# Opening an eight-core layer kernel with head 0's prefix projections instead of a separate gate stage

## The edit

The gate stage is gone. The program opens with head 0's 14 prefix tiles. Each tile is loaded once, squared on ScalarE, scaled by the norm's gain on GpSimd and split; TensorE takes both the gate products (128 columns wide, one tile at a time) and the key and value products from the same halves. Tile 0 is done in four blocks of 128 columns, one for each unit of weights. The products go to SBUF as float32 (`kv0`). Once the gates are known, 14 `upd` jobs scale and split them from there and update the state, one behind each `ft` job of a run of 26. The steps on the own tokens' norm lie between the prefix tiles. The diff, cut to its core:

```diff
...
@@ -57,43 +57,46 @@
 def plan():
 
 
-    jobs = [("own",), ("gate", 0), ("own_root",), ("gate", 1), ("gate", 2), ("gate", 3), ("own_split",)]
-    jobs += [("gate", q) for q in range(4, PT // 2)]
-    jobs += [("gate_last",)]
-
     def ft(*name):
         return ("ft",) + name
 
-
-    settle = {0: ["gate_values"], 1: ["gate_logs"], 3: ["gate_sums", "gate_scan"], 4: ["gate_max"], 5: ["gate_spread"]}
+    jobs = []
+    own = {1: ("own",), 2: ("own_root",), 3: ("own_split",), 5: ("own_gates",), 7: ("own_rows",), 9: ("own_scan",)}
+    for i in range(PT):
+        jobs.append(("pre", 0, i))
+        if i in own:
+            jobs.append(own[i])
+    jobs += [("gate_last",), ("gate_std",)]
+
+
+    settle = {0: ["gate_values"], 1: ["gate_logs"], 3: ["gate_sums", "gate_scan"], 4: ["gate_max"], 5: ["gate_spread"], 6: ["own_peaks"],
+              7: ["own_exponents"], 8: ["own_decays"], 10: ["own_columns"]}
     start = [ft(k, 0) for k in "cxbs"] + [ft("q", 0, e) for e in range(2)]
-    jobs.append(("gate_std",))
+    start += [ft(k, 0, e) for k in "kvoz" for e in range(2)] + [ft(k, j) for j in (1, 2, 3) for k in "cxbs"]
     for n, job in enumerate(start):
         jobs.append(job)
         jobs += [(step,) for step in settle.get(n, ())]
-        if 1 <= n < 5:
-            jobs.append(("kv_unit", 0, n - 1))
+        if 9 <= n < 9 + PT:
+            jobs.append(("upd", n - 9))
+        if 10 <= n < 14:
+            jobs.append(("kv_unit", 1, n - 10))
+    jobs.append(("state", 0))
     steps = {1: ["turn"], 2: ["scores"], 4: ["inter"], 5: ["intra"], 6: ["den"], 7: ["gated"], 8: ["square"], 9: ["norm"], 10: ["root"],
              11: ["rows"], 12: ["update"]}
-    own = {0: "own_gates", 2: "own_rows", 4: "own_scan", 5: "own_peaks", 7: "own_exponents", 8: "own_decays", 10: "own_columns"}
-    early = [ft(k, 0, e) for k in "oz" for e in range(2)] + [ft(k, j) for j in (1, 2) for k in "cxbs"] + [ft("c", 3), ft("x", 3)]
-    for h in range(H):
-
-        between = {i: job for i, job in enumerate(early)} if h == 0 else {6: ft("q", h, 0), 7: ft("q", h, 1), 8: ft("o", h, 0), 9: ft("o", h, 1)}
+    for h in range(1, H):
+
+        between = {6: ft("q", h, 0), 7: ft("q", h, 1), 8: ft("o", h, 0), 9: ft("o", h, 1)}
...
-    tiles = [(j, job, i) for j, job in enumerate(jobs) if job[0] in ("gate", "pre") for i in range(2 if job[0] == "gate" else 1)]
-    for m, (j, job, _) in enumerate(tiles):
-        if job[0] == "gate":
-            prep[tiles[m - 2][0] if m >= 2 else 0].append(("x", m, "gate"))
+    tiles = [(j, job) for j, job in enumerate(jobs) if job[0] == "pre"]
+
+
+    prep[0] += [("x", 0)] + [("w", ("kv", 0, e), None) for e in range(3)] + [("x", 1), ("w", ("kv", 0, 3), None)]
     for s, (j, name) in enumerate(stream):
-        at = max(stream[s - 2][0], j - LEAD) if s >= STREAM else 0
+        at = max(stream[s - 2][0], j - LEAD) if s >= STREAM else jobs.index(("pre", 0, 9 + s))
...
-        if job[0] == "pre":
-            before = tiles[m - 1][0] if m > PT else jobs.index(start[-1])
-            if job[1] and job[2] == 1:
+    for p, (j, job) in enumerate(tiles):
+        if p >= 2:
+            before = tiles[p - 1][0]
+            if p == PT:
+                before = jobs.index(ft("c", 3))
+            elif job[2] == 1:
                 before = jobs.index(("state", job[1] - 1))
-            prep[before].append(("x", m, "pre"))
+            prep[before].append(("x", p))
     for j, job in enumerate(jobs):
...
+    kv0 = place("kv0", [P, PT, 2 * HD])
     assert at[0] <= at_late
+    rewind(at[0] - 4 * KD * NX)
+    sqx = place("sqx", [P, KD, NX])
...
                 else:
 
-                    m, p = item[1], item[1] - PT
-                    if item[2] == "gate":
-                        if m >= GRAW:
-                            sp.wait_ge(*gate_low(m - GRAW))
-                            sp.wait_ge(S["x_squared"], m - GRAW + 1)
-                        sp.dma_start(graw[:, m % GRAW], x_pre[m]).then_inc(gate_loaded(m)[0], 16)
-                    elif p >= XRAW:
+                    p = item[1]
+                    if p >= XRAW:
                         sp.wait_ge(S["x_low"], p - XRAW + 1)
-                        sp.dma_start(xraw[:, p % XRAW], x_pre[p % PT]).then_inc(x_loaded(p)[0], 16)
-            if job == ("gate", PT // 2 - 1):
-                for e in (2, 3, 0, 1):
-
-                    last = max(i for i in range(PT) if i % GRAW == e)
-                    sp.wait_ge(*gate_low(last))
-                    sp.wait_ge(S["x_squared"], last + 1)
-                    sp.dma_start(graw[:, e], w_all[len(UNITS) - 4 + e]).then_inc(S[f"kv0_loaded{e}"], 16)
-                for p in range(XRAW):
-                    sp.dma_start(xraw[:, p], x_pre[p]).then_inc(x_loaded(p)[0], 16)
-            if job == ("own",):
+                    sp.dma_start(xraw[:, p % XRAW], x_pre[p % PT]).then_inc(x_loaded(p)[0], 16)
+            if job == ("pre", 0, 1):
+                for i in range(2):
+                    sp.dma_start(xo[:, 4 * i:4 * i + 4, :], x_own[:, 4 * i:4 * i + 4, :]).then_inc(S[f"x_own_loaded{i}"], 16)
...
+        def scale_tile(p):
+
+            r = xraw[:, p % XRAW]
+            pool.wait_ge(*x_loaded(p))
+            if p < PT:
+                pool.wait_ge(S["x_squared"], p + 1)
+            pool.tensor_tensor(r, r, gmain.unsqueeze(2).broadcast_to([P, KD, P]), ALU.mult).then_inc(S["x_scaled"], 1)
+
+        pool.wait_ge(S["cols_loaded"], 16)
+        scale_tile(0)
+        pool.wait_ge(S["wif_loaded"], 16)
...
+                elif item[0] == "x":
+
+                    p = item[1]
+                    if p + 1 < PT:
+                        scale_tile(p + 1)
+                    elif p >= PT:
+                        scale_tile(p)
...
                           skip_group_check=True).then_inc(S["x_gated"], 1)
+
+        def project_gates(i):
+
+            wait(pe, S["gate_rows"], i - 1)
+            out = gate_bank(i)[0:4 * H, 0:P]
+            for k in range(KD):
+                pe.matmul(out, wgs[:, k, :], xth[:, i % 2, k, :], start=k == 0, stop=False, skip_group_check=True)
+                m = pe.matmul(out[0:2 * H], wgs[:, k, 0:2 * H], xtl[:, i % 2, k, :], start=False, stop=k == KD - 1, skip_group_check=True)
+            m.then_inc(S["gate_projected"], 1)
...
             elif kind == "pre":
                 h, i = job[1:]
                 p = PT * h + i
+                pe.wait_ge(S["x_low"], p + 1)
+                if p == 0:
+
+                    for n in range(4):
+                        pe.wait_ge(*low_done(UNIT_OF[("kv", 0, n)]))
+                        c = slice(P * n, P * (n + 1))
+                        for k in range(KD):
+                            m = split_product(bank[0][:, c], (xth[:, 0, k, :], xtl[:, 0, k, :]), (kvh[:, k, c], kvl[:, k, c]), k == 0, k == KD - 1)
+                    m.then_inc(S["kv_projected"], 1)
+                    pe.wait_ge(S["wgs_ready"], 1)
+                    project_gates(0)
+                    continue
                 if i == 0:
-                    if h == 0:
-                        pe.wait_ge(S["kv0_low"], 4)
-                    for n in range(4 if h else 0):
+                    for n in range(4):
                         pe.wait_ge(*low_done(UNIT_OF[("kv", h, n)]))
-                pe.wait_ge(S["x_low"], p + 1)
-                if p >= 2:
+                if h == 0:
+                    project_gates(i)
+                    if i % 2 == 0:
+                        turn_gates(i // 2 - 1)
+                if 2 <= p < PT + 2:
+                    pe.wait_ge(S["kv0_taken"], p - 1)
+                elif p >= PT + 2:
 
                     pe.wait_ge(S["kv_low"], 3 * (p - 1))
                 for k in range(KD):
                     m = split_product(bank[p % 2][:, :], (xth[:, p % 2, k, :], xtl[:, p % 2, k, :]), (kvh[:, k, :], kvl[:, k, :]), k == 0, k == KD - 1)
                 m.then_inc(S["kv_projected"], 1)
-                if i:
+                if h and i:
                     state_update(p - 1)
+            elif kind == "upd":
+                state_update(job[1])
             elif kind == "last_update":
                 state_update(PT * (job[1] + 1) - 1)
...
-        def take_rows(q):
-            act.wait_ge(S["gate_projected"], q + 1)
-
-            wait(act, S["x_gated"], 2 * q)
-            act.activation(grow[:, :], gate_bank(q)[0:4 * H, 0:2 * P], ACT.Copy).then_inc(S["gate_rows"], 1)
+        def take_rows(i):
+            act.wait_ge(S["gate_projected"], i + 1)
+
+            wait(act, S["x_gated"], i - 1)
+            act.activation(grow[:, P * (i % 2):P * (i % 2 + 1)], gate_bank(i)[0:4 * H, 0:P], ACT.Copy).then_inc(S["gate_rows"], 1)
+
+        def square_tile(p):
+            act.wait_ge(*x_loaded(p))
+            wait(act, S["x_summed"], p)
+            act.activation(sqt[:, :, :], xraw[:, p % XRAW], ACT.Square).then_inc(S["x_squared"], 1)
...
-                elif item[2] == "pre":
-                    p = item[1] - PT
```

(157 more changed lines are left out.)

21 lines of the change are left out of this document (2 added, 19 removed).

## What the kernel has to compute

```python
xn = rms_norm(x, g_norm)                       # (2048, 1024) prompt, plus 8 decode rows for each core
proj = xn @ w_in
q, k, v, o_pre, z_ml, i_pre, f_pre, b_g, c_g, xc, z_cv, q_x, z_x = split_in(proj)
logf = log_sigmoid(f_pre + b_f)
# mLSTM, 4 heads of width 256, chunk by chunk
w_s = exp(ig + F_L - F - m_new)                # weight of each token in the state
C_new = w_C * C + einsum('s,sd,se->de', w_s, kb, vb)
n_new = w_C * n + einsum('s,sd->d', w_s, kb)
# then output gate, head norm and SiLU path; a gated convolution group; attention over 256 memory tokens
y = concat([y_ml, y_cv, y_xa]) @ w_out
out = rms_norm(x + y, g_final)
```

## Baseline

| what | value |
|---|---|
| time, median of 3 runs | 827.4 us (825.55 to 830.59) |
| span of the profiled execution, slowest core | 823.3 us (cores: 814.2 to 823.3) |
| TensorE matmul busy | 745.1 us, 91% |
| VectorE, ScalarE, GpSimd busy | 428.0, 325.8, 242.1 us |
| 512 KB loads of x tiles | 14 for the gates, 56 for the prefix |
| split of an x tile on VectorE (L1149) | 1354 ns each |
| TensorE busy in 40 slices, tenths | 3348699999999999999999999999999999979993 |
| granted TensorE clock in the slices, tenths | 9557889999999999999999999999999999989997 |

### Its profile

The page is one execution under the profiler, slowest core; times in us unless marked ns, Lnnn a source line. Parts: engine busy times, 40 slices in busy tenths (PEclk is TensorE's granted clock), DMA queues, the critical chain, the costliest instruction groups (busy, mean ns, idle before and its releaser), DMA issues.

```text
span 823.3 us, 12903 instructions; the slowest of 8 cores (814.2 to 823.3 us)
## 1 busy us (share of the span) xinstructions
PE 745.1 (91%) x4545; PEld 661.2 (80%) x4545; DVE 428.0 (52%) x687; ACT 325.8 (40%) x596; POOL 242.1 (29%) x124
## 2 busy tenths in 40 slices
PE   3348699999999999999999999999999999979993
PEld 2236579888899788889888888879898899858893
DVE  1996674564534655543554635355365346661423
ACT  3463533534324523243541332353233255374441
POOL 3472453111104421202432110352120033423341
PEclk9557889999999999999999999999999999989997
DMA  8327343343205331105522113753220432444341
GB/s 255 106 103 218 121 133 119 103 128 129 78 26 179 103 124 56 53 26 188 184 88 92 52 52 103 243 154 103 77 78 27 131 123 72 134 140 135 120 137 53
DMA packets 27911, 93.56 MB, mean 114 GB/s; under 512 B 3528, under 2 KB 4552, under 8 KB 27720
## 3 DMA queue, kind: packets, MB, share of 16 engines
q1 hardware_dynamic: 27256, 92.43, 34.7%
q10 hardware_dynamic: 592, 0.30, 0.2%
HBM read 88.46 MB, written 4.25 MB: 113 GB/s over the span
## 4 chain that ended last, share of the span: by engine, by line
PE 76%; DVE 8%; DMA 5%; ACT 4%; issue 3%; SPq 1%; POOL 1%; DVEq 0%; ACTq 0%; POOLq 0%
PE bank L596 24%; PE bank L598 23%; PE bank L597 23%; DMA raw<-w_all 3%; DMA xraw<-x_pre 2%; DVE ssq L1186 2%; ACT sth L901 1%; DVE xo L1191 1%; POOL xraw L529 1%; PE bank L755 1%; DMA graw<-x_pre 1%; DVE xtl L1182 1%; PE bank L812 1%; DVE stl L1145 1%; PE bank L780 1%
## 5 line engine op out<-in xcount | busy, mean ns | idle before, releaser
L529 POOL TENSOR_TENSOR xraw<-xraw,cols 128x1024 f32<-128x1024 f32 x56 | 119.5, 2138 | 280.2 <-DMA xraw<-x_pre 280.2
L596 PE MATMUL bank<-kvh,xth 128*128 128x512 f32 x448 | 177.2, 395 | 3.3 <-DVE xtl L1149 1.8
L598 PE MATMUL bank<-kvh,xtl 128*128 128x512 f32 x448 | 175.6, 392 | 0.0
L597 PE MATMUL bank<-kvl,xth 128*128 128x512 f32 x448 | 175.3, 391 | 0.0
L537 POOL TENSOR_TENSOR stl<-raw,sth 128x1024 fp32r<-128x1024 f32 x27 | 69.2, 2567 | 179.7 <-ACT sth L901 179.7
L596 PE MATMUL bank<-xnh,sth 128*128 128x264 f32 (+1 forms) x384 | 114.0, 297 | 8.1 <-DVE stl L1145 5.1
L598 PE MATMUL bank<-xnh,stl 128*128 128x264 f32 (+1 forms) x384 | 112.0, 292 | 0.0
L982 ACT ACTIVATE kh<-bank,wcol 128x256 fp32r<-128x256 f32 x56 | 26.6, 475 | 214.8 <-PE bank L598 211.4
L597 PE MATMUL bank<-xnl,sth 128*128 128x264 f32 (+1 forms) x384 | 111.6, 291 | 0.0
L1289 DVE SCALAR_TENSOR_TENSOR kl<-bank,wcol,kh 128x256 fp32r<-128x256 f32 x56 | 27.0, 483 | 145.2 <-ACT vh L984 145.2
L596 PEld LDWEIGHTS bank<-kvh,xth 128*128 128x128 f32 x448 | 84.4, 188 | 20.6 <-issue 4.4
(11 more groups left out here) (379 smaller groups left out, 1434.2 us busy)
## 6 DMA issues: line engine op xcount, KB each, us to landing
raw<-w_all SPq DMA_DIRECT2D x84, 512.0 KB, 4.5
xraw<-x_pre SPq DMA_DIRECT2D x56, 512.0 KB, 4.1
graw<-x_pre SPq DMA_DIRECT2D x14, 512.0 KB, 5.1
graw<-w_all SPq DMA_DIRECT2D x4, 512.0 KB, 5.1
xo<-x_own SPq DMA_DIRECT2D x2, 532.0 KB, 7.9
xres<-x_own SPq DMA_DIRECT2D x1, 1056.0 KB, 8.2
y_out<-rs SPq DMA_DIRECT2D x4, 264.0 KB, 2.5
c<-C_start SPq DMA_DIRECT2D x4, 258.0 KB, 5.0
```

What stands on the lines that cost most here:

```text
L529: pool.tensor_tensor(r, r, gmain.unsqueeze(2).broadcast_to([P, KD, P]), ALU.mult).then_inc(S["x_scaled"], 1)
L596: pe.matmul(out, lhs[0], rhs[0], start=first, stop=False, skip_group_check=True)
L597: pe.matmul(out, lhs[0], rhs[1], start=False, stop=False, skip_group_check=True)
L598: return pe.matmul(out, lhs[1], rhs[0], start=False, stop=last, skip_group_check=True)
```

## Expected

TensorE was taken as the bound from about 110 us on. First own projection near 170 us instead of 91; of 732 us behind it 77 and about 10 leave: 815, plus 6 of weight waits, 821, so 824 us, range 788 to 840.

## Measured

The kernel now needs 6.4% more time.

| what | before | after |
|---|---|---|
| median time | 827.05 us (825.55 to 830.59, 4 runs) | 882.42 us (881.51 to 884.63, 4 runs) |
| ratio, 95% interval | | 1.0639 [1.0605, 1.0673] |
| span of the profiled execution | 823.3 us (core 1) | 880.0 us (core 3) |
| TensorE busy | 745.1 us | 768.3 us |

The changed kernel is slower by 6.4%. In some executions cores of one die run 20 to 90 us longer at a lower granted clock; the ratios leave such executions out, and where nearly every execution of a kernel shows this, the die without such cores is read.

A forecast was written before the change was run, and what follows sets the result against it.

The forecast's parts named there:

- the sum: Whole kernel: first own projection near 170 us, 77 and about 10 us saved behind it, 6 of weight waits: 821.
- The state updates are only moved.: Head 0's state updates: the change was said only to move them; the sum gave this no time of its own.
- The six microseconds that the prediction gave to the run of 26 projections: Run of 26 projections with no prefix tile between them: about 6 us added for waits on weights.
- A lower clock was taken off for the opening: Behind the first own projection: about 10 us of stalls and low clock were to leave the 732 us.
- The likelier case: Narrow products at plain float32's rate: 0.22 us per 128 columns, 49 us for gates, 21 for tile 0; three in four.
- The one chance in four: Narrow products at their share of the width, 0.06 us each: 787 us in all; the likelier case had three in four.
- the 35 to 40 us: Gate products and tile 0: further saving claimed if narrow products go at their share of the width, giving 787 us.
- Tile 0 was forecast at 21 us: Opening, tile 0's 96 products of 128 columns: 21 us at the rate of plain float32.
- 91 us as the start of the first own projection: Kernel before, end of the opening: first own projection said to start only at 91.08 us.
- 170 were forecast: Changed kernel, end of the opening: first own projection to start near 170 us instead of 91.
- the hollow: TensorE before about 110 us, not busy without gaps: to take in head 0's 14 prefix tiles, 77 us.

The follow-up runs named there:

- run 20: Not a follow-up run: "run" is a verb here, as cores of one die run 20 to 90 us longer at a lower granted clock.

## Review

### Why the prediction was wrong

The forecast was 824 us in a range of 788 to 840, with 0.15 for slower by over 1%; the kernel took 882.4 us. The main cause of the slowdown is a wait that the sum did not have: 14 times, behind 14 of the 26 own projections (projections of the core's own tokens), TensorE stands still until the keys of a state update are scaled and split, 46.7 us in all, and the stretch of 120 us with these waits has a granted clock of 0.83, which costs some 15 us more (an estimate: 17.8 us of the stretch are neither wait nor work at the full pace, about 2 of them products running out ahead of a wait). With only ScalarE's and VectorE's part put ahead of the copy of the projection the kernel took 833.6 us, so this order makes 48.8 of the 55.4 us. The order alone, put into the kernel before, made it 70.6 us slower (898.9 us, one execution).

**The step that failed: "The state updates are only moved."** They were moved, with their 0.72 us each, but out of a pipeline. Before, the update of tile p - 1 stood behind the products of tile p, and scaling and split (about 2 us) had these 5.5 us and a projection of 2.9 us to hide in. Now scaling, split and update of one tile share one place behind the same projection. ScalarE takes the projection out of PSUM first, which it can only once TensorE has ended it, and TensorE's next instruction needs what comes after: 2.4 to 2.8 us of wait in eight cases, 1.8 at the least, 7.3 at most. The diff shows this without a trace: three queues have the job at the same position, and the job ahead of it ends in a hand-over from TensorE to ScalarE. The six microseconds that the prediction gave to the run of 26 projections were for weights. With all updates put behind the run these waits were 7.8 us, so the size was right for a run of nothing but projections; with the updates in the run and only the scaling and the split put ahead, the run did not wait for weights at all.

**The clock was not priced behind a wait.** A lower clock was taken off for the opening, but none was added for new gaps. In the kernel before, with the late order put into it, a tile and a projection took 4.9 us more, and only 3.0 of these were the wait. The granted clock, which the records give as full (2.4 GHz) or half of it, was 0.83 in the mean of the changed kernel's stretch with waits and 0.86 in that of the kernel before with the late order; it was 0.99 in that kernel's own order, and 0.95 in the changed kernel with the update moved back by one tile, where the waits shrink to 11.5 us. The Trainium skill (TensorE: Matmul & The Clock Gate, HAM oscillation) describes a kernel in which the wait between two groups of matmuls drops the clock to half each time, so that the next group starts slow and the gap costs more than its length; the traces agree.

**The price of narrow products was wrong in kind.** The likelier case had gate products of 128 columns at the rate of plain float32, 0.22 us, 49 us in all. They took 0.060 us, about 1 us for each tile, and 3.4 us for the first two tiles, at half the pace: some 16 us. The one chance in four was the true one for the gates, though the 35 to 40 us that it was to save do not follow from its rates: 320 products at 0.06 in place of 0.22 us are 51 us. Tile 0 was forecast at 21 us and took 20.5, and that was luck. Its products are not slow because of float32: they have a full 128 columns of weights (the side that is loaded, here the x tile), and with these the kernel before already had split products of 128 columns, 0.11 us apart at the full clock (from 286.27 on), where 256 columns take 0.12:

```profile
286.09 0.28 PE L598 MATMUL bank<-qh,kTl 128*128 128x256 f32 x1
286.21 0.22 PE L596 MATMUL bank<-qh,kTh 128*128 128x128 f32 x1
286.27 0.27 PE L597 MATMUL bank<-ql,kTh 128*128 128x128 f32 x1
286.38 0.28 PE L598 MATMUL bank<-qh,kTl 128*128 128x128 f32 x1
286.49 0.27 PE L596 MATMUL bank<-qh,kTh 128*128 128x128 f32 x1
```

All of tile 0 ran at half the pace, and so took 0.213 us for each product. The Trainium skill (TensorE: Matmul & The Clock Gate, LDWEIGHTS) gives the time of a weight load in ns as its columns divided by 1.2, from which an estimate for 128 columns is 107 ns; the trace agrees at the full clock (0.11 us), and has twice that at half the pace. Tile 0 in 512-wide products made the kernel only 3 us faster: it then took 7.5 us, but it must wait for all four units of weights and starts 10.5 us later.

**The gain of the opening was counted from the wrong row.** The prediction read 91 us as the start of the first own projection, but that row was the fourth one; the first starts at 77.5 us. Afterwards it starts at 156.5 us (170 were forecast). The two errors, 13.6 and 13.5 us, cancel in the sum, which is luck again. So the opening grew by 79 us and took in 77 us of prefix tiles: the hollow gave nothing. The time it was to give went into the 22.5 us before the first product, 15 us more for tile 0 than a later tile takes, 16 us of gate products, about 7 us of float32 products of the own tokens of which half were in later stretches before, nearly 7 us of turned gates and row sums, and 6 us of waits on VectorE. With only the scaling and the split put ahead the changed kernel is nearly level with the kernel before, 833.6 and 827.5 us, so no gain of the new opening is left to see.

**What stays open.** From head 1's first tile to the end the changed kernel takes 7.2 us more on the same core. The traces show part of it: at head 3 an update waits 4.2 us in place of 1.6 with the clock at 0.67 for 10 us, where GpSimd splits a unit of weights that VectorE split before, since the turns of the two engines are dealt out along the whole program. That was not tried by itself.

### What to carry to other kernels

When a step is moved, ask on each engine what stands ahead of it and whether that is released by the engine that will wait: a step that prepares operands on one engine and uses them on another needs a piece of the user's work between the two, in every queue. Price a wait that repeats by its length and by the clock behind it: here 3.0 us of wait cost 4.9. Before a rate is estimated for a new shape, look in the trace for one with the same widths on both sides. And before an early hollow is counted as a gain, find the first instruction of the stage that follows, by its line and in all its widths, and sum what the new opening holds.

### What the runs showed of the hardware

- At half the pace a product of 128 columns with 128 columns of weights takes twice the time of one with 16 or 8 (0.213 and 0.107 us, one right behind the other), and about as long as one of 264 columns (0.22 us); at the full clock it is 0.11 us for 128 columns and 0.12 for 264. Load and product do not add up, or 264 columns would cost the load on top: narrow products with full weights take the time of the load and gain nothing.
- In the first 24 us of TensorE's work (22.5 to 46.4 us) the granted clock of the rows is 1.00, yet gate products start 0.107 us apart and later 0.060. The records of the clock don't show the slow start; the spacing does.
- With narrow products the slow start lasted far longer. With tile 0 in narrow products the spacing stayed that of half the pace until about 47.3 us, 25 us of work without a gap. With tile 0 in 512-wide products, the only change, it went from 0.427 to 0.23 us after 4.0 us of work (33.0 to 37.0 us).
- VectorE's split of the keys, L1171, took 0.48 us with GpSimd at rest, and 2.56 us when it started 0.08 us behind a GpSimd subtraction. The timeline of the kernel after:

```profile
290.83 2.36 POOL L523 TENSOR_TENSOR stl<-raw,sth 128x1024 fp32r<-128x1024 f32 x1 [14.23 <-ACT sth L895]
290.91 2.56 DVE L1171 SCALAR_TENSOR_TENSOR kl<-kv,wcol,kh 128x256 fp32r<-128x256 f32 x1
```

In the kernel before, where the keys came from PSUM, none of the 56 took over 0.49 us. This is a price of the float32 copy in SBUF: four of the 28 instructions that split head 0's keys and values were slowed, by 6.8 us in all. The Trainium skill (SBUF — State Buffer, Who interferes with whom) says that a VectorE instruction with two SBUF inputs contends with a GpSimd instruction that reads SBUF, and that the one which comes second waits; the trace agrees. It goes with the waits of 3.4, 5.6 and 7.3 us, and not with the 2.4 us that nearly every update has.
